# Stick-breaking attention on eight cores: units of the oldest tile between the leading units of the newest

## The chip, the cores and the metric

The kernel runs on the 8 cores of one Trainium2 chip. Every core runs the same program on its own part of the tokens, with no exchange between cores. The metric is the device time in microseconds of the slowest core. The engines are TensorE (PE, matmuls and transposes; PEld is its weight load), VectorE (DVE), ScalarE (ACT), GpSimd (POOL) and SyncE (SP), which here issues every DMA.

## The reference

One transformer block in float32 over 4096 tokens with a width of 1024. It has three kinds of heads side by side: sliding-window attention, an mLSTM, and stick-breaking attention. The last is the part that matters here:

```python
def _stick_breaking(q, k, v):
    ...
    def block(args):
        q_blk, blk = args
        z = jnp.einsum('bhqd,bhkd->bhqk', q_blk, kf) * scale
        q_pos = blk * SB_BLOCK + jnp.arange(SB_BLOCK)
        before = key_pos[None, :] < q_pos[:, None]
        u = jnp.where(before, jax.nn.log_sigmoid(-z), 0.0)
        rem = lax.cumsum(u, axis=3, reverse=True) - u
        a = jnp.where(before, jnp.exp(jax.nn.log_sigmoid(z) + rem), 0.0)
        return jnp.einsum('bhqk,bhkd->bhqd', a, vf)
```

With stay = sigmoid(−z), the weight of a key is the product of the stays of all later keys, times (1 − its own stay). So a query's row is a running product from its newest key to its oldest.

## The kernel before

A core owns four query tiles of 128 tokens (`OWN` = 4), j = 0 the oldest and j = 3 the newest, spread over the sequence. Every core sees a view of 4096 keys. The first stages (up to about 687 us) project keys, values and the core's own queries; `stick_and_local` then does stick-breaking attention, with the window attention and the mLSTM of the own tiles woven in; `project` multiplies by the output weights.

In `stick_and_local` the four heads go in two pairs (`PAIRS`). Keys go in blocks of 512, n = 0 the newest to n = 7 the oldest. A unit is one (pair a, block n, tile j). Tile 3 needs all eight blocks, tile 2 those from n = 2, tile 1 from n = 4, tile 0 only n = 6 and 7. That makes 20 units for a pair, 40 in all, numbered in the order of the list `units`: by pair, then block, then tile from 3 down.

Each unit passes through the engines. TensorE computes the scores `z_ps` (L1415), on a diagonal block with a mask added (L1420, the first block of each tile). ScalarE takes the sigmoid into `stay` (L1338). VectorE runs the product from newest to oldest, one scan for each of the pair's two heads (L1642), into `left`. GpSimd copies the last column into `carry` (L1536), with which the same tile's next unit starts. TensorE turns `left` (L1429), ScalarE copies it to `left_t` (L1344), and TensorE multiplies with the values into `o_ps` (L1443). The values are differences of neighbouring value rows (`steps`), so that `left` itself serves as the weight.

TensorE's loop is written out by hand: for unit u it issues turn(u), scores(u + 2), output(u − 1), and then what tables such as `SCORES`, `M_SCORES` or `P_TURN`, keyed by u, put there. Each engine works through its own list in order and waits on semaphores. `z_ps`, `t_ps` and `o_ps` exist once; `stay` has 2 buffers, `left` and `left_t` 3.

Key blocks come by DMA into a ring of six buffers (`KEY_RING`). Load i is three transfers of 256 KB: two for the keys (L1171) and one for the values (L1173). The scores of a unit wait for all three. Load 0 is issued in the stage before, 1 to 5 at the start of this one, and from 6 on each waits until all units of load i − 6 have their scores and outputs. Between the loads stand other transfers: behind load 3 the mLSTM heads (`s_mq`, `s_mk`, 768 KB each, L1215), behind load 4 the mLSTM values (L1322), behind the first load of the second pair a block of older values (L1182) and, behind all loads, the first output weights (L1325).

## Time and profile before

| | |
|---|---|
| median of 3 runs | 976.63 us (907.16 to 1004.82) |
| profiled execution | 907.41 us |
| its span on the slowest core, 6 | 905.6 us (others from 897.0) |
| TensorE busy | 853.2 us, 94% |
| VectorE, ScalarE, GpSimd busy | 541.9, 362.0, 55.6 us |
| chain that ended last | 5% of the span, the last matmuls of `project` |

The span is the time from the first to the last instruction of a core; the execution's time is a little longer. Busy time is summed over instructions. The chain of the page reaches back only into the last stage, so for the stage of the change the timeline, the waits and the landing of the DMAs are the views to read. Times in them count from the start of the core's span.

### The profile page before, as it was taken

How to read it: one execution, taken by the hardware profiler on the slowest of the kernel's cores; microseconds unless marked ns; L12 is line 12 of the kernel's file. 1: busy time of each engine (PE TensorE's matmuls, PEld its weight loads, DVE VectorE, ACT ScalarE, POOL GpSimd, SP SyncE). 2: the span in 40 equal slices, each digit the busy share in tenths (PEclk: the TensorE clock that was granted, in tenths of full speed). 3: DMA queues.
4: the chain of work that ended last, by engine and by line, in shares of the span. 5: the costliest groups of instructions: out<-in, count | busy, mean ns of one | idle time of the engine just before them, and what ended most of it. 6: DMA issues, size and time to landing. Idle time of an engine off the chain costs nothing. (4 is left out here: it accounts for less than half of the span.)

```text
span 905.6 us, 15086 instructions; the slowest of 8 cores (897.0 to 905.6 us)
## 1 busy us (share of the span) xinstructions
PE 853.2 (94%) x6318; PEld 784.8 (87%) x6318; DVE 541.9 (60%) x748; ACT 362.0 (40%) x530; POOL 55.6 (6%) x91
## 2 busy tenths in 40 slices
PE   4888999999999999999999799999996999989798
PEld 3888999999999999999999689898884777767586
DVE  3657755685558655875573452573333987978642
ACT  4533333343334234324431441422233575576530
POOL 1200000000000000000000000200000311000000
PEclk9999999999999999999999899999996999989899
DMA  7431254233523343234336431537745932320242
GB/s 200 130 117 71 73 161 132 87 94 117 175 79 97 114 140 119 93 113 141 101 120 173 105 99 48 158 124 208 231 152 128 244 99 67 72 82 2 52 181 93
DMA packets 68685, 108.53 MB, mean 120 GB/s; under 512 B 10309, under 2 KB 50250, under 8 KB 66698
## 3 DMA queue, kind: packets, MB, share of 16 engines
q1 hardware_dynamic: 68618, 107.57, 39.8%
q8 instruction: 50, 0.82, 0.4%
q14 instruction: 17, 0.14, 0.0%
HBM read 71.57 MB, written 32.57 MB: 115 GB/s over the span
## 5 line engine op out<-in xcount | busy, mean ns | idle before, releaser
L440 PE MATMUL a_chan_ps<-a_h_hi,a_wc_hi 128*128 128x256 f32 x640 | 187.2, 292 | 4.2 <-DVE a_h_lo L175 4.2
L441 PE MATMUL a_chan_ps<-a_h_lo,a_wc_hi 128*128 128x256 f32 x640 | 182.8, 286 | 0.0
L442 PE MATMUL a_chan_ps<-a_h_hi,a_wc_lo 128*128 128x256 f32 x640 | 182.8, 286 | 0.0
L454 PE MATMUL a_tok_ps<-a_wt_hi,a_h_hi 128*128 128x264 f32 (+1 forms) x512 | 158.8, 310 | 3.3 <-ACT a_tok L409 1.6
L456 PE MATMUL a_tok_ps<-a_wt_hi,a_h_lo 128*128 128x264 f32 (+1 forms) x512 | 158.2, 309 | 0.0
L455 PE MATMUL a_tok_ps<-a_wt_lo,a_h_hi 128*128 128x264 f32 (+1 forms) x512 | 158.1, 309 | 0.0
L440 PEld LDWEIGHTS a_chan_ps<-a_h_hi,a_wc_hi 128*128 128x128 f32 x640 | 124.4, 194 | 5.4 <-issue 4.9
L441 PEld LDWEIGHTS a_chan_ps<-a_h_lo,a_wc_hi 128*128 128x128 f32 x640 | 124.6, 195 | 0.4
L442 PEld LDWEIGHTS a_chan_ps<-a_h_hi,a_wc_lo 128*128 128x128 f32 x640 | 124.5, 195 | 0.0
L454 PEld LDWEIGHTS a_tok_ps<-a_wt_hi,a_h_hi 128*128 128x128 f32 x512 | 96.3, 188 | 4.1 <-ACT a_tok L409 1.8
L455 PEld LDWEIGHTS a_tok_ps<-a_wt_lo,a_h_hi 128*128 128x128 f32 x512 | 96.4, 188 | 0.0
L456 PEld LDWEIGHTS a_tok_ps<-a_wt_hi,a_h_lo 128*128 128x128 f32 x512 | 96.1, 188 | 0.0
L482 DVE COPY a_km_tok<-a_turn_ps 128x768 f32<-128x768 f32 x16 | 15.3, 958 | 133.9 <-PE a_turn_ps L468 133.9
L1642 DVE TENSOR_TENSOR_SCAN s_left<-s_stay,s_carry,s_zero 128x513 f32<-128x513 f32 x64 | 81.5, 1317 | 20.2 <-ACT s_stay L1338 20.2
L508 DVE SCALAR_TENSOR_TENSOR a_conv<-a_km_raw,a_cw,a_conv 128x256 f32<-128x256 f32 x144 | 72.9, 506 | 5.1
L127 DVE TENSOR_REDUCE a_col_sum<-a_squares 128x256 f32<-128x2048 f32 x15 | 57.6, 3841 | 15.4 <-ACT a_squares L120 15.4
L859 PE MATMUL b_acc<-b_h_hi,b_w_hi 128*128 128x512 f32 (+1 forms) x152 | 58.6, 385 | 5.7 <-DVE b_w_lo L873 5.7
L1344 ACT ACTIVATE s_left_t<-s_t_ps 128x1024 f32<-128x1024 f32 x38 | 39.0, 1026 | 52.7 <-PE s_t_ps L1429 52.7
L859 PE MATMUL b_acc<-b_h_lo,b_w_hi 128*128 128x512 f32 (+1 forms) x152 | 57.2, 376 | 0.0
L859 PE MATMUL b_acc<-b_h_hi,b_w_lo 128*128 128x512 f32 (+1 forms) x152 | 57.1, 376 | 0.0
L366 ACT ACTIVATE a_km_raw<-a_chan_ps 128x256 f32<-128x256 f32 x48 | 18.4, 385 | 96.1 <-PE a_chan_ps L442 96.1
L151 DVE SCALAR_TENSOR_TENSOR a_xt<-a_xt,a_ng,a_inv 128x256 f32<-128x256 f32 x128 | 52.5, 479 | 0.6
(246 smaller groups left out, 1395.6 us busy)
## 6 DMA issues: line engine op xcount, KB each, us to landing
a_xt<-in_x_view SPq DMA_DIRECT2D x15, 1024.0 KB, 5.2
b_w_raw<-in_w_own SPq DMA_DIRECT2D x17, 512.0 KB, 6.5
i_keys<-ks SPq DMA_DIRECT2D x32, 256.0 KB, 5.3
tok<-a_tok SPq DMA_DIRECT2D x16, 388.0 KB, 4.4
km<-a_km_tok SPq DMA_DIRECT2D x16, 384.0 KB, 4.7
b_v<-tok SPq DMA_DIRECT2D x7, 776.0 KB, 9.3
b_km<-km SPq DMA_DIRECT2D x7, 768.0 KB, 7.1
ks<-a_ks_hi SPq DMA_DIRECT2D x16, 256.0 KB, 2.2
```

The costliest lines, as they stand in the source:

```text
L127: self.nc.vector.tensor_reduce(self.col_sum[:], self.squares[:].rearrange("p k t -> p t k"), AX.X, ALU.add).then_inc(self.summed, 1)
L151: self.nc.vector.scalar_tensor_tensor(out=x[:, k, :], in0=x[:, k, :], scalar=self.ng[:, k:k + 1], in1=self.inv[:], op0=ALU.mult, op1=ALU.m ...
L440: nc.tensor.matmul(out, wc_hi[:, i, k, :], hi[:, k, :], start=(k == 0), stop=False)
L441: nc.tensor.matmul(out, wc_hi[:, i, k, :], lo[:, k, :], start=False, stop=False)
L442: mm = nc.tensor.matmul(out, wc_lo[:, i, k, :], hi[:, k, :], start=False, stop=(k == KC - 1))
L454: nc.tensor.matmul(out, hi[:, k, t], wt_hi[half][:, k, :], start=(k == 0), stop=False)
L455: nc.tensor.matmul(out, hi[:, k, t], wt_lo[half][:, k, :], start=False, stop=False)
L456: mm = nc.tensor.matmul(out, lo[:, k, t], wt_hi[half][:, k, :], start=False, stop=(k == KC - 1))
L508: nc.vector.scalar_tensor_tensor(out=conv[:, m, :], in0=src[:, m, tap:tap + GROUP], scalar=cw[:, m, tap:tap + 1], in1=conv[:, m, :], op0=A ...
L859: mm = nc.tensor.matmul(out, stationary, moving, start=(k == 0 and n == 0), stop=(k == KC - 1 and n == 2))
L1344: nc.scalar.activation(left_t[u % T_RING][:], t_ps[:], ACT.Copy).then_inc(left_t_done, 1)
L1642: nc.vector.tensor_tensor_scan(l[:, r, ::-1], s[:, r, ::-1], zero[:].to_broadcast([P, W + 1]), start, ALU.mult, ALU.add).then_inc(scanned, 1)
```

## The change

Two tables replace the plain order. `BLOCK_ORDER` gives for each pair the blocks that its ten loads bring: 0, 6, 1, 7, 2, 3, 4, 5, 6, 7. `TILES_OF_LOAD` gives the tiles that use each load: the first four loads serve one unit each (tile 3 with block 0, tile 0 with 6, tile 3 with 1, tile 0 with 7), and the last two no longer serve tile 0. Blocks 6 and 7 are therefore loaded twice in a pair. There are still 20 units in a pair; the loads of a pair rise from 8 to 10. All that counted loads by `KEY_BLOCKS` now counts by `PAIR_LOADS`.

```diff
--- before.py
+++ after.py
@@ -1132,7 +1132,10 @@
 KEY_BLOCKS = SEQ // KEY_BLOCK
 PAIRS = SB_HEADS // 2
 PAIR_W = 2 * HEAD
-LOADS = PAIRS * KEY_BLOCKS
+BLOCK_ORDER = (0, 6, 1, 7, 2, 3, 4, 5, 6, 7)
+TILES_OF_LOAD = ((3,), (0,), (3,), (0,), (3, 2), (3, 2), (3, 2, 1), (3, 2, 1), (3, 2, 1), (3, 2, 1))
+PAIR_LOADS = len(BLOCK_ORDER)
+LOADS = PAIRS * PAIR_LOADS
 
 
 class StickInputs:
@@ -1165,7 +1168,7 @@
 
     def load_block(self, queue, i):
 
-        a, n, b = i // KEY_BLOCKS, i % KEY_BLOCKS, i % KEY_RING
+        a, n, b = i // PAIR_LOADS, BLOCK_ORDER[i % PAIR_LOADS], i % KEY_RING
         first = (KEY_BLOCKS - 1 - n) * KEY_BLOCK
         for part in range(2):
             queue.dma_start(self.keys[b][part].bitcast(F32), self.A["ks"][part][a * P:(a + 1) * P, first:first + KEY_BLOCK]).then_inc(self.kv_in[b], 16)
@@ -1227,9 +1230,10 @@
     zs, y, qs_hi, qs_lo = own["zs"], own["y"], own["qs_hi"], own["qs_lo"]
     q_t, k_t, v_own, v_prev, za, gate = (own[n] for n in ("q_t", "k_t", "v_own", "v_prev", "za", "gate"))
 
-    units = [(a, n, j) for a in range(PAIRS) for n in range(KEY_BLOCKS) for j in range(OWN - 1, (KEY_BLOCKS - 1 - n) // 2 - 1, -1)]
+    by_load = [(a * PAIR_LOADS + at, (a, n, j)) for a in range(PAIRS) for at, n in enumerate(BLOCK_ORDER) for j in TILES_OF_LOAD[at]]
+    units = [unit for _, unit in by_load]
     UNITS = len(units)
-    load_of = lambda u: units[u][0] * KEY_BLOCKS + units[u][1]
+    load_of = lambda u: by_load[u][0]
     units_through = lambda i: sum(1 for u in range(UNITS) if load_of(u) <= i)
     first_of = lambda a, j: min(u for u, (ua, _, uj) in enumerate(units) if (ua, uj) == (a, j))
     before_it = lambda u: max(v for v in range(u) if (units[v][0], units[v][2]) == (units[u][0], units[u][2]))
@@ -1313,7 +1317,7 @@
                         sp.wait_ge(z_done, units_through(i - KEY_RING))
                         sp.wait_ge(out_done, units_through(i - KEY_RING))
                     inputs.load_block(sp, i)
-                    if i == KEY_BLOCKS:
+                    if i == PAIR_LOADS:
                         sp.wait_ge(steps_done, 1)
                         inputs.load_older(sp, 1)
                     if i == 3:
@@ -1525,9 +1529,9 @@
             def _(pool):
                 def value_steps(a):
 
-                    inputs.wait(pool, a * KEY_BLOCKS)
+                    inputs.wait(pool, a * PAIR_LOADS)
                     pool.wait_ge(inputs.older_in, 16 * (a + 1))
-                    b = a * KEY_BLOCKS % KEY_RING
+                    b = a * PAIR_LOADS % KEY_RING
                     nc.gpsimd.tensor_tensor(values[b][:], older[:], values[b][:], ALU.subtract).then_inc(steps_done, 1)
                 value_steps(0)
                 for u in range(UNITS):
@@ -1614,7 +1618,7 @@
                     nc.vector.tensor_copy(left_t[u % T_RING][:], t_ps[:]).then_inc(left_t_done, 1)
 
                 def stick_y(a):
-                    dve.wait_ge(out_done, units_through((a + 1) * KEY_BLOCKS - 1))
+                    dve.wait_ge(out_done, units_through((a + 1) * PAIR_LOADS - 1))
                     if a == 0:
                         dve.wait_ge(newest_kept, 1)
                     for j in range(OWN):
```

How that moves instructions on TensorE, at the start of the stage, from the scores of unit 2 on (`i_keys3` is the buffer of load 3, and `s_left1` holds unit 1). Before:

```order
L1415 MATMUL s_z_ps<-i_keys2,k_qs_hi 128x512 x4
L1415 MATMUL s_z_ps<-i_keys2,k_qs_lo 128x512 x2
L1429 MATMUL s_t_ps<-i_ident,s_left1 128x128 x8
L1415 MATMUL s_z_ps<-i_keys2,k_qs_hi 128x512 x4
L1415 MATMUL s_z_ps<-i_keys2,k_qs_lo 128x512 x2
L1420 MATMUL s_z_ps<-i_mask_hidden,i_mask_ident 128x128 x2
L1443 MATMUL s_o_ps<-s_left_t0,i_values0 64x128 x8
L1456 MATMUL s_s_ps<-k_k_t,k_h_own 64x128 x12
L1429 MATMUL s_t_ps<-i_ident,s_left2 128x128 x8
L1415 MATMUL s_z_ps<-i_keys3,k_qs_hi 128x512 x4
L1415 MATMUL s_z_ps<-i_keys3,k_qs_lo 128x512 x2
```

After:

```order
L1419 MATMUL s_z_ps<-i_keys2,k_qs_hi 128x512 x4
L1419 MATMUL s_z_ps<-i_keys2,k_qs_lo 128x512 x2
L1433 MATMUL s_t_ps<-i_ident,s_left1 128x128 x8
L1419 MATMUL s_z_ps<-i_keys3,k_qs_hi 128x512 x4
L1419 MATMUL s_z_ps<-i_keys3,k_qs_lo 128x512 x2
L1447 MATMUL s_o_ps<-s_left_t0,i_values0 64x128 x8
L1460 MATMUL s_s_ps<-k_k_t,k_h_own 64x128 x12
L1433 MATMUL s_t_ps<-i_ident,s_left2 128x128 x8
L1419 MATMUL s_z_ps<-i_keys4,k_qs_hi 128x512 x4
L1419 MATMUL s_z_ps<-i_keys4,k_qs_lo 128x512 x2
```

The scores of unit 3 now read load 3 where they read load 2, and those of unit 4 read load 4 where they read load 3. The mask has gone from unit 3 to units 1 and 5.

On VectorE, the scans of units 0 to 3, and the first of the window's front work. Before:

```order
L1642 SCALAR_TENSOR_TENSOR s_left0<-s_stay0,s_zero 128x513 x2
L1642 SCALAR_TENSOR_TENSOR s_left1<-s_stay1,s_carry,s_zero 128x513 x2
L1642 SCALAR_TENSOR_TENSOR s_left2<-s_stay0,s_carry,s_zero 128x513 x2
L1642 SCALAR_TENSOR_TENSOR s_left0<-s_stay1,s_zero 128x513 x2
L1551 TENSOR_SCALAR s_neg_sink<-s_sink 128x6
L1554 TENSOR_SCALAR s_s_ps<-s_s_ps,s_first_mask 64x2x3x64
```

After:

```order
L1646 SCALAR_TENSOR_TENSOR s_left0<-s_stay0,s_zero 128x513 x2
L1646 SCALAR_TENSOR_TENSOR s_left1<-s_stay1,s_zero 128x513 x2
L1646 SCALAR_TENSOR_TENSOR s_left2<-s_stay0,s_carry,s_zero 128x513 x2
L1646 SCALAR_TENSOR_TENSOR s_left0<-s_stay1,s_carry,s_zero 128x513 x2
L1555 TENSOR_SCALAR s_neg_sink<-s_sink 128x6
L1558 TENSOR_SCALAR s_s_ps<-s_s_ps,s_first_mask 64x2x3x64
```

Unit 1 has become one that starts without a carry (the oldest tile's first), and unit 3 one with a carry. Units 0 and 2, and 1 and 3, now belong to the same tile.

## Rows read from the trace of the kernel before

**Rows 1.** The page's first line, and core 3 in the view of all cores.
```profile
span 905.6 us, 15086 instructions; the slowest of 8 cores (897.0 to 905.6 us)
...
core 3: 900.5 us, clock 0.975
```

**Rows 2.** Waits from 686 to 850 us, core 6: total, times, longest.
```profile
DVE s_left L1642 <- ACT s_stay L1338: 23.9, 19, 5.7
...
PE s_z_ps L1415 <- DMA i_values<-steps: 6.2, 1, 6.2
```

**Rows 3.** Timeline of VectorE: start, us, what, idle before and its releaser.
```profile
698.12 2.46 DVE L1642 TENSOR_TENSOR_SCAN s_left<-s_stay,s_carry,s_zero 128x513 f32<-128x513 f32 x2 [5.71 <-ACT s_stay L1338]
...
701.59 2.46 DVE L1642 TENSOR_TENSOR_SCAN s_left<-s_stay,s_carry,s_zero 128x513 f32<-128x513 f32 x2 [1.01 <-ACT s_stay L1338]
...
784.85 2.45 DVE L1642 TENSOR_TENSOR_SCAN s_left<-s_stay,s_carry,s_zero 128x513 f32<-128x513 f32 x2
```

**Rows 4.** Timeline of GpSimd, the carry copies.
```profile
700.64 0.19 POOL L1536 COPY s_carry<-s_left 128x2 f32<-128x2 f32 x1 [7.99 <-DVE s_left L1642]
...
781.84 0.19 POOL L1536 COPY s_carry<-s_left 128x2 f32<-128x2 f32 x1 [3.24 <-DVE s_left L1642]
```

**Rows 5.** Timeline of TensorE: scores of units 3, 4, 5, 6, a turn, scores 11, a mask.
```profile
701.85 0.73 PE L1415 MATMUL s_z_ps<-i_keys,k_qs_hi 64*128 64x512 f32 x4
...
706.25 0.73 PE L1415 MATMUL s_z_ps<-i_keys,k_qs_hi 64*128 64x512 f32 x4
...
709.19 0.73 PE L1415 MATMUL s_z_ps<-i_keys,k_qs_hi 64*128 64x512 f32 x4
...
713.22 0.73 PE L1415 MATMUL s_z_ps<-i_keys,k_qs_hi 64*128 64x512 f32 x4
...
719.71 1.09 PE L1429 MATMUL s_t_ps<-i_ident,s_left 128*128 128x128 f32 x8 [0.39 <-DVE s_left L1642]
...
732.13 0.73 PE L1415 MATMUL s_z_ps<-i_keys,k_qs_hi 64*128 64x512 f32 x4
...
749.32 0.44 PE L1420 MATMUL s_z_ps<-i_mask_hidden,i_mask_ident 128*128 128x128 f32 x2
```

**Rows 6.** Timeline of SyncE: the values' transfers of loads 3, 4, 5 and 7 issued.
```profile
693.86 0.90 SPq L1173 DMA_DIRECT2D i_values<-steps  x1
...
699.72 0.68 SPq L1173 DMA_DIRECT2D i_values<-steps  x1
...
708.17 0.45 SPq L1173 DMA_DIRECT2D i_values<-steps  x1
...
714.10 0.47 SPq L1173 DMA_DIRECT2D i_values<-steps  x1
```

**Rows 7.** Those four transfers, in that order: size, us from issue to landing.
```profile
i_values<-steps SPq DMA_DIRECT2D x1, 256.0 KB, 11.0
...
i_values<-steps SPq DMA_DIRECT2D x1, 256.0 KB, 13.2
...
i_values<-steps SPq DMA_DIRECT2D x1, 256.0 KB, 8.9
...
i_values<-steps SPq DMA_DIRECT2D x1, 256.0 KB, 12.3
```

**Rows 8.** Stretch 704 to 716, core 6: length, busy times, clock, DMA share, GB/s.
```profile
704.00:716.00 12.00, 11.99 (x149) 9.20 (x146) 11.66 (x14) 6.07 (x7) 3.61 (x5) 1.00 1.07 283
```

**Rows 9.** Core 3: scores of units 6 and 7, and a stretch with the clock (after PE busy).
```profile
706.80 1.22 PE L1415 MATMUL s_z_ps<-i_keys,k_qs_hi 64*128 64x512 f32 x4 [2.94 <-DMA i_values<-steps]
...
712.19 1.11 PE L1415 MATMUL s_z_ps<-i_keys,k_qs_hi 64*128 64x512 f32 x4
...
708.00:713.00 5.00, 5.00 (x32) 0.50 1.00 306
```

**Rows 10.** Core 2: the scores of unit 6, and the stretch behind them.
```profile
710.95 0.73 PE L1415 MATMUL s_z_ps<-i_keys,k_qs_hi 64*128 64x512 f32 x4 [2.43 <-DMA i_values<-steps]
...
711.00:716.00 5.00, 5.00 (x53) 1.00 1.00 274
```

## The prediction

> **What bounds the kernel now.** I read the page first. Its longest of eight cores is core 6 with a span of 905.6 us [rows 1]; the profiled execution took 907.41 us, so 1.8 us lie around the span. All working below is against 907.41. The median of the three times shown is 976.63 us, but the lowest of them is 907.16, next to the profiled one; my number is for an execution like those two, and I take the same difference in microseconds for any other.
>
> The change touches the stick-breaking stage alone. Per unit TensorE does turn, scores and output, 709.19 − 706.25 = 2.94 us from one unit's scores to the next [rows 5]; VectorE does two scans, about 2.46 us, and its side work [rows 3]. In the 12 us from 704 both are practically full: TensorE 11.99, VectorE 11.66 us busy [rows 8]. So early in the stage every microsecond in which TensorE stands still moves the end, and there is little elsewhere to win it back from.
>
> Then the waits of the stage, for the thing that the order of units could relieve. A scan waits for the carry that GpSimd copies from the tile's scan before. If that were late, VectorE's idle time would end at GpSimd's copy. It doesn't: the list puts VectorE's waits before a scan at ScalarE's stay (19 waits, 23.9 us) and names no copy [rows 2]. The chained scans show it singly. Unit 1's scan begins at 698.12 after 5.71 us idle, released by the stay. Its carry out is copied at 700.64 for 0.19, done at 700.83; unit 2's scan begins at 701.59, again released by the stay [rows 3, 4]. In the second pair the copy is done at 781.84 + 0.19 = 782.03, and the next chained scan starts at 784.85, since VectorE has other work till then [rows 3, 4].
>
> Last, the transfers. SyncE's queue is fed in program order, and in that 12 us stretch the share of the DMA engines is 1.07, full [rows 8]. Counting a load's landing from its values' transfer: load 3 is issued at 693.86 and takes 11.0, so 704.86. Load 4: 699.72 + 13.2 = 712.92, for 1.5 MB of mLSTM heads stand between. Load 5: 708.17 + 8.9 = 717.07. Load 7: 714.10 + 12.3 = 726.4 [rows 6, 7]. TensorE needs load 3 today for the scores of unit 4 at 706.25 and load 4 for those of unit 6 at 713.22 [rows 5]. The margins are 1.4 and 0.3 us: this core just keeps up.
>
> **What the change does, part by part.** Four pieces.
>
> *Chains taken apart.* In each pair, two places where a scan follows the scan that it depends on get another unit between them, four in all. Worth at present: nothing, as above. A bound from the other side: were each link fully exposed, it would be the 0.06 us from a scan's end (698.12 + 2.46 = 700.58) to the copy at 700.64, plus the copy's 0.19, so 4 × 0.25 = 1.0 us [rows 3, 4]. I take 0 and keep −1.0 for the range.
>
> *Blocks are eaten faster.* Load number i still means the i-th transfer group on the queue, of the same 768 KB in the same place between the head loads. But a leading load now feeds one unit where loads 2 and 3 fed two. Units 0 to 3 take loads 0 to 3, units 4 and 5 take load 4, units 6 and 7 load 5, units 8 to 10 load 6. So the scores of unit 3, at 701.85 today with load 2 long there, must wait for 704.86, 3.0 us. The scores of unit 4, at 706.25 today, must wait for load 4, until 712.92. The second wait contains the first: 712.92 − 706.25 = **+6.7 us** [rows 5 to 7]. Nothing covers it. TensorE's queue is in order, and behind the waiting scores stand output 1, turn 3 and all that follows; ScalarE's next stay and VectorE's next scan wait for them, as does SyncE, which may issue load 7 only after output 1. After that the distance in time is as today: unit 6 wants load 5 at 712.92 + (713.22 − 706.25) = 719.9, and it is there at 717.07. Load 6 is issued after load 5 and output 0, both earlier than it needs. Load 7 waits for output 1, which follows the scores of unit 4 and so ends 2 to 4 us behind 712.92; it is issued some 3 us later than now and lands near 730; unit 11's scores are at 732.13 today and so near 739 then [rows 5 to 7]. No third wait on this core.
>
> *The clock.* TensorE would be idle from about 701.9 to 704.9. Then come the scores, output 0, window scores and turn 2, 706.25 − 701.85 = 4.4 us today with a mask that goes [rows 5], so about 4.1, and it is idle again from 709.0 to 712.9. Two cores have such a gap today, at the same load. In core 3 a wait of 2.94 us for load 4 ends at 706.80, the granted clock is then 0.50, which is the 1.2 GHz level, and from these scores to the next it takes 712.19 − 706.80 = 5.39 us instead of 2.94. In core 2 a wait of 2.43 us ends at 710.95 and the clock stays at 1.00 [rows 9, 10]. Mine is 3.9 us, behind a stretch that is half idle itself, nearer to core 3's. I take 5.39 − 2.94 = **+2.4 us**; the other end is 0. The Trainium skill's page "TensorE: Matmul & The Clock Gate", section "HAM oscillation — how this bites in real kernels", says that a wait for a DMA between bursts of matmuls lets the clock fall and the next burst starts cold; by it the sum keeps this term, without it the sum is the rival below at 912.9. Core 3 agrees and core 2 shows that a somewhat shorter gap can pass.
>
> *The mask and the rest.* The oldest tile's diagonal mask, two matmuls in 0.44 us, of which I count 0.35, as their end overlaps what follows [rows 5], leaves unit 15 and unit 35, where TensorE sets the pace, for units 1 and 21. Unit 1 stands before a wait for a load anyway, unit 21 where VectorE is late. So **−0.7 us**. During the long wait VectorE finishes its softmax front work, and the waits of TensorE for a scan just behind, 0.39 us at 719.71 [rows 5] and a shorter one before, go: **−0.5 us**. The four added loads, 3.1 MB, lie where the queue has room; the first block of the second pair now waits for six outputs, not four, two units or some 6 us later, and is first used behind the carry of unit 17, eleven units on, 32 us at 2.94. The output weights leave the queue two units later too and are used only after the stage. GpSimd's copies keep their number. These I cost at 0; their cover is the slack just named, and the price beyond it would be one for one.
>
> The sum: 6.7 + 2.4 − 0.7 − 0.5 = +7.9, so 907.4 + 7.9 = **915.3 us**, 0.9% slower. The other cores won't overtake by much: core 3, at 900.5, already has a wait and its clock fall [rows 1, 9]. Core 2's unit 6 waits for load 4 today; when unit 4 does so instead, the loss there is the distance of two units, 713.22 − 706.25 = 7.0 us, much as here [rows 5, 10].
>
> **The rivals.**
>
> *Same waits, the clock stays up.* Core 2's case [rows 10]; or it falls in the first gap and is back before the second ends. 907.4 + 6.7 − 0.7 − 0.5 = 912.9 us.
>
> *Not slower.* This needs load 4 in time for unit 4, at 706.25, which is 6.5 us after its values are issued and not 13.2. The links are then worth their bound: 907.4 − 1.0 − 0.7 = 905.7 us. For it: the values are issued well before, and a transfer may overtake a larger one. Against it: the DMA engines are full [rows 8], the 1.5 MB of heads stand ahead, and load 3, ahead of them, took 11.0 itself [rows 7]. The point from which it decides is load 4's landing, one microsecond of time for each behind 706.25.
>
> *Slower by over 2%.* The waits go on: load 5 lands too late as well. If it took load 4's 13.2 us it would land at 721.4, 1.5 us behind the need at 719.9, giving 916.8. To cross 2%, 925.6 us, it would have to land at 719.9 + 10.3 = 730 or the loads 5 to 7 be late by that together, through the ring: load 7 waits for output 1, which now waits for load 4. Against it stand 2.8 us of margin at load 5 and some 9 at load 7. About 927 us if so.
>
> That the change doesn't do what it says is excluded by the order of the instructions, shown above.
>
> **How the numbers follow.** The waits with the clock fall 0.52, at 915.3. The same without it 0.28, at 912.9. Not slower 0.11. Over 2% slower 0.05. The remaining 0.04 is for things unlisted. A range for the first two: 912.9 less the 1.0 us of the links and some 2 us by which the landing of load 4 may vary (rows of 8.9 to 13.2 us for like transfers), 910; 915.3 plus a second clock fall of 2.4 and a load 5 late by 1.5, 919. That leaves out 0.16 to 0.2. A measurement of this kernel can tell about 2% from no change. Faster by over 2% would be below 889, for which no row offers the time: 0.02. Slower by over 2%: 0.05. Within: 0.93.
>
> **What would show it.** In the changed kernel, on core 6 or whichever is slowest: two waits of TensorE's score matmuls for values, where there was one, the longer one 3 to 4 us before the fifth unit's scores, which start some 6 to 7 us later relative to the first scan; granted clock 0.50 behind it; landings of loads 3 to 5 unmoved; VectorE still released by the stay at the units between which something was put; the period of 2.94 us at the stage's end unchanged. The prediction is wrong if load 4 lands early, if VectorE proves to have waited for the copies after all, or if unit 6 or 8 waits for its load as well.

## The result, and the profile after

| | before | after |
|---|---|---|
| median of 7 runs each, us | 905.59 | 913.67 |
| ratio with its 95% interval | | 1.0083, 1.0062 to 1.0103 |
| difference by the ratio, us | | +7.5 (5.6 to 9.3) |
| profiled execution, us | 907.41 | 911.3 |

The kernel is slower by 0.8%, and a slowdown of that size is measured here without doubt. Runs in which the clock of a whole die was low are left out of all comparisons; that is why the 976.63 us at the top of this document doesn't come back.

The page after, its span line, busy times and transfers, shows what the change adds in itself: 16 instructions and four loads of 0.79 MB in decimal units (111.68 MB in all). TensorE is no busier than before.

```profile
span 909.5 us, 15102 instructions; the slowest of 8 cores (898.9 to 909.5 us)
...
PE 852.0 (94%) x6318; PEld 783.8 (86%) x6318; DVE 544.1 (60%) x748; ACT 362.2 (40%) x530; POOL 52.6 (6%) x91
...
DMA packets 71950, 111.68 MB, mean 123 GB/s; under 512 B 10501, under 2 KB 52490, under 8 KB 69962
```

The waits of the slowest core, 3, from 686 to 850 us (total, times, longest), against [rows 2]: TensorE now waits three times for values, for unit 1 as before and, new, for units 3 and 4. VectorE is still released before its scans by ScalarE's stay, 19 times, and no GpSimd copy releases anything.

```profile
DVE s_left L1646 <- ACT s_stay L1342: 28.1, 19, 4.8
...
PE s_z_ps L1419 <- DMA i_values<-steps: 11.1, 3, 4.1
```

TensorE's timeline in that core, the scores of units 0, 1, 3, 4, 5 and 6 (start, us, what, idle before and its releaser). The wait of unit 1, for load 1, is there in the kernel before too; those of units 3 and 4 are the change's, against [rows 5].

```profile
686.58 0.98 PE L1419 MATMUL s_z_ps<-i_keys,k_qs_hi 64*128 64x512 f32 x4 [1.89 <-PEq L646]
...
692.21 1.22 PE L1419 MATMUL s_z_ps<-i_keys,k_qs_hi 64*128 64x512 f32 x4 [3.29 <-DMA i_values<-steps]
...
703.19 1.22 PE L1419 MATMUL s_z_ps<-i_keys,k_qs_hi 64*128 64x512 f32 x4 [4.12 <-DMA i_values<-steps]
...
712.86 0.73 PE L1419 MATMUL s_z_ps<-i_keys,k_qs_hi 64*128 64x512 f32 x4 [3.72 <-DMA i_values<-steps]
...
717.19 0.91 PE L1419 MATMUL s_z_ps<-i_keys,k_qs_hi 64*128 64x512 f32 x4
...
721.76 0.73 PE L1419 MATMUL s_z_ps<-i_keys,k_qs_hi 64*128 64x512 f32 x4
```

The values of loads 3 and 4 as SyncE issues them, and then the time from issue to landing of each: 692.10 + 11.0 = 703.1 and 699.73 + 13.1 = 712.8, which is where the two waits end. The durations are those of [rows 7], 11.0 and 13.2.

```profile
692.10 0.43 SPq L1176 DMA_DIRECT2D i_values<-steps  x1
...
699.73 0.59 SPq L1176 DMA_DIRECT2D i_values<-steps  x1
```

```profile
i_values<-steps SPq DMA_DIRECT2D x1, 256.0 KB, 11.0
...
i_values<-steps SPq DMA_DIRECT2D x1, 256.0 KB, 13.1
```

Cores differ by some us in when they begin the stage, so I count in each core from the scores of unit 0 and take means over the eight cores of a profile. Load 4 lands 24.4 us behind that point before and 24.0 after: unmoved. The scores of unit 4 start at 17.1 before and at 24.05 after, **7.0 us later**. They wait on all eight cores, from 2.2 to 8.8 us.

The same count gives a table by part of the stage. A part ends where the turn of that unit starts.

| mean of 8 cores, us | stage | start to turn 8 | 8 to 20 | 20 to 24 | 24 to 28 | 28 to end |
|---|---|---|---|---|---|---|
| before | 163.5 | 39.5 | 51.5 | 15.2 | 18.0 | 39.3 |
| after | 168.2 | 46.5 | 51.5 | 14.3 | 16.5 | 39.3 |

The first pair loses 7.0 us at its start. The start of the second pair gives 0.8 + 1.5 = 2.3 us back (15.16 − 14.35 and 18.04 − 16.55 before rounding). From turn 8 to turn 20 nothing seems to move, but two masks trade places there: the one that leaves unit 15 gives 0.4 us and the one that comes to unit 21 costs 0.4, as the two runs with one pair each show below. So the second pair gives 2.3 − 0.4 = 1.9 us in all, and the first costs 7.0 − 0.4 = 6.6.

### The profile page after: what moved, and what is told of

The parts are those of the page before. It is cut to its first block and busy times, and to the rows that moved or that the text cites. A ratio compares the mean times of both kernels' runs of the same rounds, so it can differ in the third digit from the quotient of the medians.

```text
span 909.5 us, 15102 instructions; the slowest of 8 cores (898.9 to 909.5 us)
## 1 busy us (share of the span) xinstructions
PE 852.0 (94%) x6318; PEld 783.8 (86%) x6318; DVE 544.1 (60%) x748; ACT 362.2 (40%) x530; POOL 52.6 (6%) x91
## 2 busy tenths in 40 slices
DMA packets 71950, 111.68 MB, mean 123 GB/s; under 512 B 10501, under 2 KB 52490, under 8 KB 69962
## 5 line engine op out<-in xcount | busy, mean ns | idle before, releaser
L1646 DVE TENSOR_TENSOR_SCAN s_left<-s_stay,s_carry,s_zero 128x513 f32<-128x513 f32 x64 | 81.4, 1314 | 17.1 <-ACT s_stay L1342 17.1
L508 DVE SCALAR_TENSOR_TENSOR a_conv<-a_km_raw,a_cw,a_conv 128x256 f32<-128x256 f32 x144 | 80.3, 558 | 5.1
L127 DVE TENSOR_REDUCE a_col_sum<-a_squares 128x256 f32<-128x2048 f32 x15 | 57.6, 3842 | 16.5 <-ACT a_squares L120 16.5
```

The lines of the kernel that those rows point to most:

```text
L127: self.nc.vector.tensor_reduce(self.col_sum[:], self.squares[:].rearrange("p k t -> p t k"), AX.X, ALU.add).then_inc(self.summed, 1)
L508: nc.vector.scalar_tensor_tensor(out=conv[:, m, :], in0=src[:, m, tap:tap + GROUP], scalar=cw[:, m, tap:tap + 1], in1=conv[:, m, :], op0=A ...
L1646: nc.vector.tensor_tensor_scan(l[:, r, ::-1], s[:, r, ::-1], zero[:].to_broadcast([P, W + 1]), start, ALU.mult, ALU.add).then_inc(scanned, 1)
```

## The experiments

Both kernels were rewritten for these runs so that each pair has its own list of (block, tiles) per load. `OLD` and `NEW` below are the two orders. The ratios are against the kernel before, run on the same chip.

**One pair at a time.**

```diff
-LOADS_OF_PAIR = (NEW, NEW)   # what the change does
+LOADS_OF_PAIR = (NEW, OLD)   # e4_first_pair_only
+LOADS_OF_PAIR = (OLD, NEW)   # e3_second_pair_only
```

> Only the first pair takes the new order. Theory: all of the loss and none of the small gain, 1.008 to 1.011, with the wait of 3 to 4 us before the scores of unit 4 on every core. Rival (half of the loss in each pair): 1.004.

> Only the second pair of heads takes the new order, the first keeps the old. Theory (the whole loss is in the start of the first pair, where the queue is full; in the second pair two masks fall where TensorE waits anyway): 0.997 to 1.000, stage 1 to 2 us shorter than before. Rival (interleaving costs in every pair): 1.003 to 1.005.

Measured: first pair only 1.0075 (1.0059 to 1.0090), 914.15 us; second pair only 0.9974 (0.9963 to 0.9985), 905.07 us. The stage is 170.7 and 161.3 us long, +7.2 and −2.2, which adds up to about what the change has, +4.7. From turn 8 to turn 20 it takes 51.1 us with the new order in the first pair alone and 51.9 with it in the second alone, against 51.5. Of the −2.2, 0.8 lie before turn 8 (38.7 against 39.5), where this run has the old order: that part is a difference between two executions, and the second pair's own gain in this profile is 1.4 us. All of the loss is in the first pair. The second pair alone is the one version here whose interval against the kernel before lies wholly below 1 with the output kept; the time of the first pair alone is a little under what I expected.

**The order of tiles or the number of loads?** The old order of units, but block 2 comes twice, once for tile 3 and once for tile 2, so that unit 3 takes load 3 and unit 4 load 4, with every chain where it was.

```diff
-OLD = (0:(3), 1:(3), 2:(3, 2), 3:(3, 2), ...)
+DUP = (0:(3), 1:(3), 2:(3), 2:(2), 3:(3, 2), ...)   # first pair
```

> The order of units of the kernel before, but in the first pair block 2 is loaded twice, once for tile 3 and once for tile 2, so that loads feed units as in the changed kernel up to unit 5 (0, 1, 2, 3, then load 4 for units 4 and 5). No unit of the oldest tile moves. Theory (what costs is that each early load feeds one unit): TensorE waits 3 us or more before the scores of unit 4 on every core, and the ratio is that of the first-pair run, 1.006 to 1.010. Rival (the order of the tiles, with its carries and masks, costs): 0.999 to 1.001.

Measured: 1.0116 (1.0101 to 1.0132), 915.05 us, slower still than the change and above the range that I expected. Start to turn 8 takes 46.7 us, and unit 4 waits on all cores. The stage is 169.8 us, no longer than with the first pair's new order; the excess in time lies in the slowest core alone and stays unexplained (over all runs compared, the mean of the eight cores' spans is 8.1 us above the kernel before here and 7.8 in `e4`). Scores of units 3 and 4, core 0:

```profile
703.44 1.22 PE L1420 MATMUL s_z_ps<-i_keys,k_qs_hi 64*128 64x512 f32 x4 [3.62 <-DMA i_values<-steps]
...
713.00 0.74 PE L1420 MATMUL s_z_ps<-i_keys,k_qs_hi 64*128 64x512 f32 x4 [1.53 <-DMA i_values<-steps]
```

The loss needs no unit of the oldest tile and no chain taken apart; a load for every unit is enough.

**An empty queue.** In both kernels the mLSTM's heads and values are no longer transferred; GpSimd writes 0.5 into their buffers. The mLSTM's part of the output is thereby left out.

```diff
-                    if i == 3:
-                        heads.load_heads(sp)
-                    if i == 4:
-                        sp.dma_start(v1, A["tok"]...)
+                nc.gpsimd.memset(mq[:], 0.5)    # and mk, v1
```

> The changed kernel without the transfers of the mLSTM heads and values: GpSimd fills their places with a constant, so the mLSTM part of the output is left out. The key loads then have the queue to themselves. Theory (the new order costs only because the queue is full of these 2.3 MB at the start): loads 4 and 5 land 8 to 12 us sooner, no wait before the scores of units 4 and 6, 0.995 to 0.999 of the kernel before. Rival (the key loads alone are already too slow for one load a unit): a wait of 2 us or more stays before unit 4, 1.003 or more.

> The kernel before without the transfers of the mLSTM heads and values (GpSimd fills their places, the mLSTM part of the output is left out): the control for the same edit in the new order, which gave 0.9987 with stages of 162.2 us on average over the cores. Theory (without the load of the queue the new order is no worse, and keeps its 2 us of better placed masks and clock in the second pair): this one is at 0.997 to 1.000, with stages of 162 to 163 us. Rival (the new order costs even with an empty queue): 0.993 or below, stages at 160 us.

Measured: 0.9987 (0.9974 to 0.9999), 904.45 us for the new order and 1.0009 (0.9992 to 1.0027), 906.77 us for the old. Load 4 now lands at 17.4 instead of 24.0, 6.6 us sooner and not the 8 to 12 that I expected; load 5 at 19.8 instead of 28.9. The scores of units 2 to 5 in core 1, a row with a wait in none of them:

```profile
696.40 1.22 PE L1415 MATMUL s_z_ps<-i_keys,k_qs_hi 64*128 64x512 f32 x4
...
699.27 0.73 PE L1415 MATMUL s_z_ps<-i_keys,k_qs_hi 64*128 64x512 f32 x4
...
703.29 0.73 PE L1415 MATMUL s_z_ps<-i_keys,k_qs_hi 64*128 64x512 f32 x4
...
706.23 0.73 PE L1415 MATMUL s_z_ps<-i_keys,k_qs_hi 64*128 64x512 f32 x4
```

Two cores, 5 and 7, still wait for loads 3 or 4, 0.6 to 2.4 us, and start to turn 8 takes 40.2 us against 39.6 in the old order. Without the mLSTM's transfers the new order loses nothing in time, so the slowdown comes from the new order's earlier need for load 4 together with the bytes that stand ahead of it.

**Behind the next load.** The heads' transfers go one load later, in the change and in the kernel before.

```diff
-                    if i == 3:
+                    if i == 4:
                         heads.load_heads(sp)
```

> The changed kernel with one edit: the two transfers of the mLSTM heads (1.5 MB) are issued behind load 4, not behind load 3. Theory (the cost is the wait of unit 4's scores for load 4, which stands behind the heads): load 4 lands some 5 us sooner relative to its neighbours, the wait before the scores of unit 4 shrinks from 3.7 to under 1 us or goes, and the kernel is 3 to 5 us faster than the changed one, so about 1.003 to 1.005 times the kernel before instead of 1.008. Rival (the order of the units itself costs, or the heads merely make someone else wait): the wait moves to GpSimd's first product with the heads and from there to the scans, and the ratio stays at 1.008.

> The kernel before with the same edit: heads behind load 4. Control for the first run. Theory: the kernel before had 0.3 us of margin at load 4 on its longest core and waits there on two others, so it gains a little: 0.998 to 1.000. Rival (moving the heads is worth as much in either order, so it says nothing of the change): the same 3 to 5 us as in the first run, 0.995.

Measured: 1.0089 (1.0071 to 1.0107), 914.93 us for the changed order; 0.9989 (0.9974 to 1.0003), 906.03 us for the old. My theory's time missed for the first. Load 4 does land earlier, at 20.1, and unit 4 waits for it on two cores only. But load 5, now behind the heads, lands at 33.1 instead of 28.9, and unit 6 waits for it 2.1 to 6.5 us. Scores of units 3, 4 and 6, core 0:

```profile
703.01 1.22 PE L1419 MATMUL s_z_ps<-i_keys,k_qs_hi 64*128 64x512 f32 x4 [3.94 <-DMA i_values<-steps]
...
709.40 0.73 PE L1419 MATMUL s_z_ps<-i_keys,k_qs_hi 64*128 64x512 f32 x4
...
722.04 1.22 PE L1419 MATMUL s_z_ps<-i_keys,k_qs_hi 64*128 64x512 f32 x4 [5.24 <-DMA i_values<-steps]
```

The wait moved to whichever load stands behind the heads. The Trainium skill's page "DMA: Bandwidth & Descriptors", section "Queues, rings and completion order", says that each DMA engine takes the descriptors of a ring in ring order; the landings of both runs agree with it, though transfers don't finish strictly in that order: in the change the first keys of load 4 landed at 20.1 and the second transfer of the heads, issued ahead of them, at 21.1. That load 5 lands 4.2 us later than in the change, though the same bytes are ahead of it in both, I can't explain. The queue was slower before it came to load 5: the last of the heads landed at 28.0 here, and load 4, which has the same bytes up to it in the change, at 24.0 there. The same move in the old order (`e2`) delayed load 5 by 0.7 us only.

**Later still.** Heads and mLSTM values go behind load 5, and the tables that place the mLSTM's work move it by up to three units. `e12` is the same with the new order in the second pair alone.

```diff
-M_SCORES = {5: 0, 9: 1, 13: 2, 17: 3}
+M_SCORES = {7: 0, 11: 1, 15: 2, 18: 3}
...
-                    if i == 3:
+                    if i == 5:
                         heads.load_heads(sp)
```

> The changed kernel with the mLSTM heads and values behind load 5 and the mLSTM steps of the first two tiles some two units later, so that all key loads that the first eight units need stand first in the queue. Theory (the wait goes to whoever stands behind the 2.3 MB, and loads 4 and 5 in front of them end it): load 5 lands near 24 us from the first scores, no wait of over 1 us before the scores of units 4 and 6; at load 6, behind the heads, one may come, at most 3 us; 0.997 to 1.003. Rival (the bytes wanted in the first 40 us are too many in any order): a wait of 5 us or more before unit 8, and 1.006 or more.

> The same late mLSTM steps and transfers with the old order in the first pair and the new one in the second. Control for the run with the new order in both. Theory: 0.995 to 0.999. Rival (late mLSTM steps cost by themselves, since their products fall where TensorE is the pace): 1.001 or more.

Measured: 1.0078 (1.0066 to 1.0090), 913.63 us, and 1.0009 (0.9997 to 1.0021), 907.45 us. Both miss what I expected. Load 5 is there in time, but unit 3 waits for load 3 up to 4.2 us and unit 8 for load 6, now the one behind the heads, up to 3.6 us. Start to turn 8 is 42.6 us against 36.6 in `e12`. The shift of the mLSTM has a cost of its own: 8 to 20 takes 54.5 and 55.3 us instead of 51.5, and 20 to 24 takes 16.3 and 16.6. Between these two, which share the shift, the new order of the first pair still costs 0.7%: no place that I tried for the heads' bytes makes it free.

**The carry.** The kernel before with a second GpSimd copy ahead of each carry copy, so that every carry comes later.

```diff
+                    nc.gpsimd.tensor_copy(spare[:, u, :].unsqueeze(2), left[u % L_RING][:, :, 0:1])
                     nc.gpsimd.tensor_copy(carry[:, a, j, :].unsqueeze(2), left[u % L_RING][:, :, 0:1]).then_inc(carried, 1)
```

> The kernel before, with the carry copied by GpSimd once more, to a spare place, ahead of each real copy, so that each carry comes 0.2 us later or more. Theory (the carry is never what a scan waits for): 1.000, stage unchanged within 0.5 us. Rival (scans chained behind each other wait for the carry, so taking chains apart has worth and the gain was only hidden by the loss): at least 0.2 us for each of the 32 carried scans that would wait, up to 6 us, 1.003 to 1.007, and VectorE's idle time before chained scans ends at the copy.

Measured: 1.0004 (0.9988 to 1.0019), 905.70 us. VectorE's waits before its scans, core 0, still name only the stay:

```profile
DVE s_left L1644 <- ACT s_stay L1339: 20.4, 19, 3.5
```

A carry that is one copy later costs nothing that this interval of 1.4 us either way could show. That rules out a wait at most of the 32 carried scans, 0.2 us each and up to 6 us, but not the 1.0 us that the prediction kept as a bound for its four places; for those the traces speak. In the kernel before, one scan in one of the eight cores ends its wait at a copy, unit 1's in core 3:

```profile
691.48 2.47 DVE L1642 TENSOR_TENSOR_SCAN s_left<-s_stay,s_carry,s_zero 128x513 f32<-128x513 f32 x2 [0.35 <-POOL s_carry L1536]
```

In the change none does, in any core. So the chains that it takes apart were as good as never waited for.

**The clock.** TensorE does 12 spare transposes ahead of unit 3's scores and 20 ahead of unit 4's, in time in which it would wait. They first wait for the semaphore `newest_kept` (left out below).

```diff
+                    if u in BUSY:   # {1: 12, 2: 20}
...
+                        for _ in range(BUSY[u]):
+                            nc.tensor.transpose(m_ps[:, 1, :], ident[:], ident[:])
                     scores(u + 2)
```

> The changed kernel with spare transposes on TensorE, 12 ahead of the scores of unit 3 and 20 ahead of those of unit 4, where it waits for loads (a stretch of 0.13 us each at 2.4 GHz). They compute nothing that is used. Theory (a part of the loss is the granted clock at 1.2 GHz behind the waits): the clock stays at 1.00 behind unit 4's scores, and unit 4 to 5 takes 3.0 us instead of 4.4 to 5.4; 1 to 2 us faster than the changed kernel, 1.006 to 1.007. Rival (the clock costs nothing, since what follows waits for other things): 1.008 as the changed one, or above it by the spare work.

Measured: 1.0082 (1.0065 to 1.0099), 912.34 us. Behind unit 3's scores the clock still falls in the core shown (3.47 us of wait are left ahead of them, and the granted clock is 0.50 behind). Behind unit 4's it stays up: from unit 4's scores to unit 5's it is 2.9 to 3.0 us on seven of eight cores, and start to turn 8 takes 45.0 us instead of 46.5, with unit 4's scores at the same 24.0. Core 4, units 4 and 5:

```profile
712.29 0.73 PE L1420 MATMUL s_z_ps<-i_keys,k_qs_hi 64*128 64x512 f32 x4 [1.58 <-DMA i_values<-steps]
...
715.22 0.73 PE L1420 MATMUL s_z_ps<-i_keys,k_qs_hi 64*128 64x512 f32 x4
```

But the time is that of the change, and not what I expected. The 1.4 us (46.48 − 45.04) are 0.0015 and would lie within either interval: inconclusive as to the time. The mean of the eight cores' spans over all runs compared is 904.4 us against the change's 906.1, from another series; that points the way of the profile without settling it.

**The second pair's gain.** Three more runs with the old first pair. `e13` keeps the chains: blocks 0 and 1 for tile 3, then 6 and 7 for tile 0. `e14` puts block 2 ahead of 6 and 7, so that tile 2's mask stays in unit 23. `e10` is `e3` with the heads one load later.

```diff
-NEW = (0:(3), 6:(0), 1:(3), 7:(0), 2:(3, 2), ...)       # second pair, e3
+      (0:(3), 1:(3), 6:(0), 7:(0), 2:(3, 2), ...)       # e13
+      (0:(3), 1:(3), 2:(3, 2), 6:(0), 7:(0), ...)       # e14
```

> First pair in the old order. In the second pair the units of the oldest tile come early too, but behind both leading units of the newest (blocks 0, 1 of tile 3, then 6, 7 of tile 0), so the chains of scans stay chained as before while all masks but one stand where the changed kernel has them. Theory (the gain of 2 us in the second pair is from masks that leave units 23, 28 and 35): units 20 to 24 in 14.3 us, 24 to 28 in 16 to 17, stage 161 to 162, 0.997 to 0.999, as with the interleaved order there. Rival (the gain is what the change is for, the chains taken apart): units 20 to 24 in 14.8 us or more, 1.000.

> As the run before, but the oldest tile's two units stand one unit later, behind unit 23, so that tile 2's mask stays at unit 23. Theory (the 0.5 us between units 20 and 24, and the cores that need 16 us for them, are that mask, ahead of the stretch in which VectorE is late): units 20 to 24 in 14.8 us again, on some cores 16, then 24 to 28 near 17, stage 162, 0.998 to 1.000. Rival: 14.3 as with the mask at 25.

> The new order in the second pair alone, and the heads issued behind load 4: the two edits that each came out at or under the kernel before (0.9974 and 0.9989). Theory (they act in different places and add): 0.995 to 0.998. Rival (both are worth what run-to-run differences give): 0.999 to 1.001.

Measured, with three parts of the stage:

| | ratio | median, us | 8 to 20 | 20 to 24 | 24 to 28 | stage |
|---|---|---|---|---|---|---|
| before | | | 51.5 | 15.2 | 18.0 | 163.5 |
| e3 | 0.9974 (0.9963 to 0.9985) | 905.07 | 51.9 | 14.3 | 17.1 | 161.3 |
| e13 | 0.9988 (0.9968 to 1.0008) | 906.53 | 51.5 | 14.7 | 16.7 | 161.3 |
| e14 | 0.9989 (0.9973 to 1.0005) | 906.44 | 51.5 | 15.1 | 17.3 | 162.1 |
| e10 | 1.0000 (0.9974 to 1.0026) | 906.11 | 51.9 | 14.3 | 17.1 | 160.9 |

The oldest tile's first mask stands in unit 21 in `e3`, whose scores come ahead of turn 20, and in unit 22 in `e13`, whose scores come behind it. So the two parts have to be read together: turn 8 to turn 24 takes 66.2 us in `e3` and 66.2 in `e13`, on every core. By 20 to 24 alone `e13` looks 0.4 us worse, which is only the mask's new side of turn 20. The chained order is as fast as the interleaved one: taking the chains apart gives nothing in the second pair. In `e14`, with tile 2's mask back in unit 23, it takes 66.6 us on every core, 0.35 more; that is what the place of this mask is worth. The kernel before takes 66.3 to 66.4 us on six cores and 67.6 and 67.7 on cores 0 and 2, where the clock falls.

The times of `e3`, `e13` and `e14` can't be told apart, since their intervals overlap. `e10` adds the two edits that each looked good and its ratio misses what I expected. The mean of the eight cores' spans over all runs compared is 899.9 us for the kernel before on this chip, 899.2 in `e3`, 899.3 in `e13`, 899.9 in `e14` and 899.1 in `e10`: the cores of `e10` are in the mean as fast as those of `e3`, and the difference in its median is that of the slowest core alone.

## Why the prediction was right and where it was wrong

Predicted were 915.3 us and +7.9 on the profiled execution; measured were 913.67 us and +7.5 (5.6 to 9.3). The base was 1.8 us too high, as I stood on a profiled execution of 907.41 and the median is 905.59, so the differences are what to compare. The wait that the forecast rests on was right. Two steps failed: the second pair's term, where only one mask was priced and the clock not at all, and the step from microseconds to what can be measured, which held anything within 2% for no change.

That +7.9 lies near +7.5 is in part luck. Against the stage in the two profiles, +4.7, it is 3.2 us too high, by two errors on the same side:

| us | in the sum | in the two profiles |
|---|---|---|
| first pair, start to turn 8 | 6.7 + 2.4 − 0.5 = 8.6 | 7.0 |
| first pair, unit 15's mask | −0.35 | −0.4 |
| second pair | −0.35 | −1.9 |
| together | 7.9 | 4.7 |

The 2.8 us by which the time grows more than the stage of these two profiles are no term of mine; where they come from is said at the end.

**The carry costs nothing: right.** No copy releases a scan after, and before it was one wait of 0.35 us in one core. VectorE's scans of core 3 stand behind ScalarE's stay, as those of [rows 3] did, only for longer, because the scores come late. `e6` and the pair `e3` and `e13` show it from the other side.

```profile
705.95 2.46 DVE L1646 TENSOR_TENSOR_SCAN s_left<-s_stay,s_carry,s_zero 128x513 f32<-128x513 f32 x2 [4.84 <-ACT s_stay L1342]
...
714.93 2.46 DVE L1646 TENSOR_TENSOR_SCAN s_left<-s_stay,s_carry,s_zero 128x513 f32<-128x513 f32 x2 [3.68 <-ACT s_stay L1342]
```

**The wait for load 4, +6.7: right, shown.** Unit 4's scores start 7.0 us later in the mean of the cores, and load 4's landing didn't move. `e5` gives the same loss by the number of loads alone and `e8` takes it away with the bytes ahead. The wait for load 3 came as well, contained in it. Load 5, and all later ones, were in time as the margins said. Load 7 landed at 721.5 in core 3 and not near 730: from its issue at 716.27 that is 5.2 us and not the 12.3 that I had taken over; nothing hung on it.

**The clock, +2.4: the mechanism right, the size too large.** The granted clock in one-us stretches of core 3 (length, busy times, then the clock, DMA share, GB/s): TensorE comes out of its 3.72 us wait at 712.86 at full clock and falls to 0.50, the 1.2 GHz level, some 1.5 to 2 us later. Behind unit 3's wait of 4.12 us it stands at 0.50 from the start; that costs nothing here, since the wait for load 4 contains it.

```profile
703.00:704.00 1.00, 0.81 (x4) 0.72 (x6) 0.00 (x0) 0.00 (x0) 0.00 (x0) 0.50 1.05 186
...
713.00:714.00 1.00, 1.00 (x10) 0.59 (x12) 0.00 (x0) 0.13 (x1) 0.00 (x0) 1.00 0.99 267
714.00:715.00 1.00, 1.00 (x16) 0.95 (x12) 0.07 (x1) 0.90 (x1) 0.00 (x0) 0.60 1.07 315
715.00:716.00 1.00, 1.00 (x8) 0.72 (x5) 1.00 (x1) 0.00 (x0) 0.00 (x0) 0.50 0.96 306
...
718.00:719.00 1.00, 1.00 (x12) 0.67 (x10) 0.00 (x0) 0.58 (x2) 0.00 (x0) 1.00 0.96 293
```

From these scores to the next it is 717.19 − 712.86 = 4.33 us, not core 3's 5.39 of [rows 9]. Over the cores it is 2.9 to 5.4 us, 4.43 in the mean, so the term is 4.43 − 2.94 = 1.5 us. The Trainium skill's page "TensorE: Matmul & The Clock Gate", section "HAM oscillation — how this bites in real kernels", has the burst behind a DMA wait start cold. Unit 3's scores agree, at 0.50 from their start; behind unit 4's wait the first part ran at full clock and the cold part came later, so the measurement decides against the full price there.

**The catch-up, −0.5: right, and what I left out.** From unit 4's scores to turn 8 it takes 22.4 us in the mean both before and after, though the clock adds 1.5 after. Before, it takes 21.6 us on the six cores with no wait or only a short one; after, 20.9 on core 0, where the clock stays up. The catch-up is thus 0.7. The other 0.9 is what cores 2 and 3 lost there before, 23.4 and 26.7 us against 21.6 by their waits for load 4 and core 3's clock fall: (1.8 + 5.1) / 8 = 0.9. They lose it no longer. I had costed core 6 alone, and the waits of others didn't enter. One profile of each kernel is little for such sums: start to turn 8, 39.5 us before, takes 38.7 to 39.0 in the four other runs that have the kernel before's first pair and transfers (`e3`, `e6`, `e13`, `e14`), and 47.5 in `e4` against the change's 46.5. By the means of these the start of the first pair costs 47.0 − 39.0 = 8.0 us.

**The second pair, −0.35 by one mask: the term that failed.** Measured is −1.9 in these two profiles, and −1.4 in `e3`. I priced only the oldest tile's mask, put its new place in unit 21 at nothing because VectorE would be late there, and gave the first units of the other tiles no look, though the diff moves them as well. In unit 21 it costs 0.4 us. Tile 2's mask stood in unit 23, where TensorE sets the pace, and stands in unit 25 now, just ahead of a turn that waits for VectorE anyway (0.52 us at 801.13 below, 0.88 before), so it is hidden: where no clock falls, 20 to 24 takes 14.8 us before and 14.35 after. Tile 1's went from unit 28 to 30, which puts 0.4 us into 28 to 32 (14.7 us instead of 14.3); the oldest tile's leaves 32 to 36, with 12.7 instead of 13.1. In 24 to 28 a core whose clock stays up takes 16.1 us in either order. So all the masks of the second pair together give some 0.2 us, a little less than the 0.35 that I had, and by other places.

The rest is the clock, for which my sum had nothing in the second pair. In 20 to 24 the kernel before has two cores with 16.1 and 16.2 us instead of 14.8. All cores have the same wait of 1.23 us at that place; in core 0 what follows runs at the low clock, in core 6 it doesn't:

```profile
784.87 1.82 PE L1429 MATMUL s_t_ps<-i_ident,s_left 128*128 128x128 f32 x8 [1.23 <-DVE s_left L1642]
```

```profile
787.35 1.09 PE L1429 MATMUL s_t_ps<-i_ident,s_left 128*128 128x128 f32 x8 [1.23 <-DVE s_left L1642]
```

In 24 to 28 it has 18.0 us in the mean and the change 16.5, against those 16.1. These parts lie at and behind TensorE's wait for ScalarE. TensorE in core 6 before, a turn and the two scores around, the wait of 2.44 us among them, and the clock of the 5 us behind it:

```profile
794.18 1.07 PE L1429 MATMUL s_t_ps<-i_ident,s_left 128*128 128x128 f32 x8 [0.88 <-DVE s_left_t L1614]
...
797.69 1.22 PE L1415 MATMUL s_z_ps<-i_keys,k_qs_hi 64*128 64x512 f32 x4 [2.44 <-ACT s_stay L1338]
...
803.07 0.91 PE L1415 MATMUL s_z_ps<-i_keys,k_qs_hi 64*128 64x512 f32 x4
```

```profile
795.00:800.00 5.00, 2.56 (x17) 1.63 (x17) 2.42 (x3) 4.05 (x5) 0.00 (x0) 0.66 0.88 290
800.00:805.00 5.00, 5.00 (x42) 3.92 (x38) 4.10 (x7) 2.16 (x3) 0.62 (x2) 0.65 0.03 12
```

In core 3 after, the wait is 2.44 us too, and full clock stands behind it. It is so in core 4 of `e4` as well, which has the old order in this pair (third line):

```profile
801.13 1.06 PE L1433 MATMUL s_t_ps<-i_ident,s_left 128*128 128x128 f32 x8 [0.52 <-DVE s_left_t L1618]
...
804.63 0.72 PE L1419 MATMUL s_z_ps<-i_keys,k_qs_hi 64*128 64x512 f32 x4 [2.44 <-ACT s_stay L1342]
...
805.13 0.73 PE L1420 MATMUL s_z_ps<-i_keys,k_qs_hi 64*128 64x512 f32 x4 [2.44 <-ACT s_stay L1343]
```

```profile
805.00:810.00 5.00, 4.70 (x53) 3.35 (x50) 5.00 (x6) 3.37 (x4) 0.61 (x2) 1.00 0.29 71
```

Over the stretch 780 to 820 us the granted clock before is 0.87 in core 0 and 0.91 in the mean of eight, after 0.96 and 0.98, and in `e3` 0.95 in the mean. Core 0, before and after:

```profile
780.00:820.00 40.00, 35.20 (x308) 26.36 (x306) 31.17 (x40) 27.90 (x46) 2.41 (x9) 0.87 0.32 87
```

```profile
780.00:820.00 40.00, 35.55 (x355) 27.33 (x354) 33.44 (x43) 28.96 (x48) 2.61 (x10) 0.96 0.51 126
```

Six kernels have the second pair's old order with its mLSTM in place (before, `e2`, `e4`, `e5`, `e6`, `e9`) and six the new one (after, `e1`, `e3`, `e7`, `e8`, `e10`). The part 20 to 24 has 16.1 us or more on 12 of the 48 old cores and on none of the 48 new ones. The part 24 to 28 takes 17.6 us in the mean of the old and 16.9 of the new. So the clock does fall less with the new order, but the two kernels compared here stand at the ends: over the twelve the two parts give 32.73 − 31.27 = 1.5 us back, and less the 0.4 of unit 21's mask the second pair gives 1.1 us and not 1.9. No run isolates why the clock stays up more often.

**What can be measured: wrong.** I took 2% as what a measurement of this kernel can tell from no change, and gave 0.93 to a time within it. The time did lie within 2%, but the ratio's interval is 0.4% wide in all, and +0.8% lies far outside no change. The forecast in microseconds said "slower", and the chances should have said so too: the rivals with waits held 0.80, at +0.6 and +0.9%.

**The period at the end: right.** From unit 28's turn on the stage takes 39.3 us in every kernel; masks shift inside it only.

**What stays open.** The stage grows by 4.7 us in the profiles, the time by 7.5. Most of that gap is which executions were profiled. The mean of the eight cores' spans is 901.9 us in the profiled execution of the kernel before, while over all its runs compared it is 899.1 to 899.9 in each of four series. For the change it is 905.1 in the profiled one and 906.1 over all. So the change costs 3.2 us by these two executions and 6.2 to 7.1 by all of them. The estimate from the parts above, 8.0 − 0.4 − 1.1 = 6.5 us, agrees. What is left open is the slowest core: in runs with the new order's waits the time is up by −0.4 to 4.2 us more than the stage is, in those without by −0.2 to 2.6, and no run says why.

## What to carry to other kernels

Where units are spread over more loads at the start of a stage, list for each load when it lands and when it will be wanted; a load that is just in time today is 7 us late if it is wanted two units sooner. Untying a dependency gains only if some wait in the trace ends at it, and a second copy in its path is a cheap test. In a full queue, moving a transfer moves the wait to the load behind it, and every first unit with a mask that a new order moves is a term of the sum, not only the one that the order is about. One profile of each kernel can stand at two ends: read the same stretch in every run that shares it before giving a term its size.

## What the runs showed of the hardware

The clock can fall after the wait and not with it: 1.00 for 1 to 2 us behind a wait of 3.72 us, then 0.50. A wait of 2.44 us is followed by 0.65 in one execution and by 1.00 in another, with the same order of work in this pair (`before` and `e4`); a wait of 1.23 us by the low clock in two cores and by full clock in six. Transposes without use kept the clock at 1.00 behind unit 4's wait on seven of eight cores, where it otherwise cost 1.5 us in the mean, but not behind unit 3's in the core shown. Load 4's values, 256 KB that land 13.1 us after their issue with 1.5 MB ahead, landed 6.6 us sooner in the mean of the cores, counted from the stage's start, when these bytes were gone.
